# Decoder trunk on eight cores: shared transfers for the first two FFN 1 blocks, and weights cast from DRAM to DRAM ahead of use

## The chip, the cores and the metric

The kernel runs as one program on the eight cores of one Trainium2 chip. The cores exchange nothing; each works on its own 2048 prompt positions and its own 16 sample sequences. The metric is the device time of the slowest core in microseconds, the median of several runs. All rows below are from one profiled execution, on its slowest core, core 4.

## What is computed

One step of a decoder trunk of one layer, with a prompt group and a sample group that share all weights. Cut to what matters:

```
h = x + 1/2 * SwiGLU_1(rms(x))                       # FFN 1, 1024 -> 2816 -> 1024
z = rms(h) @ W_in -> q_A k_A v_A q_B k_B v_B gate_A gate_B
A: window attention over 128 keys, with sinks;  B: three dilations (1, 4, 16), 129 keys each, mixed by denominators
h = h + W_out( sigmoid(gate_A) * (o_A @ W_a) + sigmoid(gate_B) * (o_B @ W_b) )
h = h + CrossAttn(rms(h), memory keys / values)
h = h + 1/2 * SwiGLU_2(rms(h))                       # FFN 2, same sizes
y = rms_final(h);   k, v rows and memory k, v are outputs too
```

Inputs and outputs are float32 in DRAM; matrix products run in bf16.

## The kernel before

**Work lists.** A planner (`plan`) writes one list of steps. Each engine (PE, ACT, DVE, POOL, SP) walks this list in order and executes the steps that it has a part in, so the order on every engine, DMA issues included, is the order of the list. Semaphores between engines follow from the plan.

**First stage (`plan1`).** Eight blocks of 512 rows go through FFN 1: block 0 (`h3`, the last rows of the neighbour's part, the halo), blocks 1 to 4 (the own rows; block 1 has 640, with the sample rows as a fifth tile), and blocks 5 to 7 (the rest of the halo). For each block: 22 `gu` steps (gate and up product of 128 hidden columns, 16 matmuls of 128x512; block 1 has 16 more of 128 columns in each), the projection of the previous block (`qj`), and 6 `dn` steps (down product). Attention units of the previous block (S, T, V) stand between `gu` and `dn` steps. From block 6 on the cached attention of the samples takes these places.

**Last stage (`plan3`).** After the dilation-16 units and the gate products come four chunks c0 to c3 of the own rows. For each chunk: 22 `gu` steps of FFN 2, and between them the "chain" of the next chunk (`chain_at`: mixing of attention rows `mx`, branch products `br`, `out`, cross attention with `mq` and `mo`), then 6 `dn` steps.

**Norms.** `na` is ScalarE's Square with a sum (L1512) and POOL's two small operations (L1855, L1857), `nb` is VectorE's scaling (L1656), `nc` the transpose on PE (L1300) and its copy (L1663 or L1518).

**Weights.** Three slots of 1 MB (`wslot`), taken in turn by weight jobs. The first load of a job reads float32 and casts it on the way: only POOL's queue (software, q0) issues those (`pool_ahead`, L1839). Then SP (hardware queue, q1) stores the bf16 tile to a scratch in DRAM (L1941 or L1951), and later uses reload from there (L1945). A slot is free when the job three before has been used and its store has landed (`w_free`). FFN 1's `gu1` and `d1` weights are loaded with the cast twice, for block 0 and again for block 1, and stored from block 1. The weights of the last stage (gate, br, out, mq, mo, gu2, d2) are cast on their first use, in c0's time, and stored.

**Other transfers that the prediction names.** `o_kv` stores of new key and value rows (L1876, POOL), out of two staging tiles `st` that ScalarE fills anew (L1544, L1546); `cc`, 16 DRAM to DRAM casts of the memory caches (L2347, POOL), 1 MB of float32 read and 0.5 MB of bf16 written each; `ml`, loads of a tile's attention rows (L2757 and L2758, SP); `gl`, loads of stored gates (L2739, SP); `ld`, loads of rows of x (L1957, SP).

## Time and profile before

| what | value |
|---|---|
| median of 3 runs | 2711.98 us (2710.14 to 2725.19) |
| the profiled execution's own time | 2712.99 us |
| its span, core 4 (slowest) | 2711.5 us; the fastest core, core 6: 2678.9 us |
| PE busy | 2314.3 us, 85% of the span |
| DVE, ACT, POOL busy | 1209.4, 860.6, 393.2 us |
| DMA, mean over the span | 172 GB/s |
| stages of core 4, by PE's rows | first matmul of FFN 1 at 53.7, block 2 at 380.5, c0's FFN 2 at 1855.1, c1's at 2088.9, c2's at 2297.3 |

In the rows, a timeline row is: start, duration, engine, line, operation, output and input tiles, count, and in brackets the engine's idle time before it and what ended it. A row of waits is: us in total, times, longest. PE is the engine with least idle time, so its idle time is what can be won; idle time of another engine counts only where PE waits for it.

### The profile page before, as it was taken

How to read it: one execution, taken by the hardware profiler on the slowest of the kernel's cores; microseconds unless marked ns; L12 is line 12 of the kernel's file. 1: busy time of each engine (PE TensorE's matmuls, PEld its weight loads, DVE VectorE, ACT ScalarE, POOL GpSimd, SP SyncE). 2: the span in 40 equal slices, each digit the busy share in tenths (PEclk: the TensorE clock that was granted, in tenths of full speed). 3: DMA queues.
4: the chain of work that ended last, by engine and by line, in shares of the span. 5: the costliest groups of instructions: out<-in, count | busy, mean ns of one | idle time of the engine just before them, and what ended most of it. 6: DMA issues, size and time to landing. Idle time of an engine off the chain costs nothing.

```text
span 2711.5 us, 44562 instructions; the slowest of 8 cores (2678.9 to 2711.5 us)
## 1 busy us (share of the span) xinstructions
PE 2314.3 (85%) x13976; PEld 1153.4 (43%) x13976; DVE 1209.4 (45%) x2452; ACT 860.6 (32%) x2150; POOL 393.2 (15%) x815
## 2 busy tenths in 40 slices
PE   2999789799999999998988977777788689788996
PEld 1445344344444444444545433343343244344553
DVE  2334233355455455553454334434442543745341
ACT  1122122344344453443444354232031131124210
POOL 1010110111111111123344112111001000000100
PEclk9999899899999999999999998898899899899998
DMA  6989997655555545348678784669569534543432
GB/s 138 180 160 210 215 253 172 202 175 150 186 169 170 166 156 188 136 121 201 141 149 183 207 244 132 182 157 238 153 156 211 197 136 152 203 179 129 161 117 92
DMA packets 108817, 465.59 MB, mean 172 GB/s; under 512 B 21456, under 2 KB 34384, under 8 KB 73136
## 3 DMA queue, kind: packets, MB, share of 16 engines
q1 hardware_dynamic: 68192, 317.60, 34.5%
q0 software_dynamic: 40400, 145.15, 28.2%
q8 instruction: 122, 2.00, 0.3%
q14 instruction: 103, 0.84, 0.1%
HBM read 470.30 MB, written 102.31 MB: 211 GB/s over the span
## 4 chain that ended last, share of the span: by engine, by line
PE 56%; DMA 20%; issue 7%; DVE 7%; ACT 6%; SPq 2%; POOL 1%; DVEq 0%; ACTq 0%; POOLq 0%
PE ps L1314 20%; PE ps L1334 15%; DMA arena<-w_gu 6%; DMA wscr<-arena 4%; PE ps L1350 4%; PE ps L2476 2%; ACT arena L1612 2%; DMA o_kv<-arena 2%; PE ps L2433 2%; DMA arena<-wscr 2%; PE ps L1300 1%; DMA arena<-w_d 1%; SPq L2758 1%; DVE arena L1773 1%; DVE arena L1656 1%
## 5 line engine op out<-in xcount | busy, mean ns | idle before, releaser
L1314 PE MATMUL ps<-arena 128*128 128x512 bf16 x4224 | 972.0, 387 | 96.2 <-DMA arena<-w_gu 55.6
L1314 PEld LDWEIGHTS ps<-arena 128*128 128x128 bf16 x4224 | 409.1, 99 | 589.1 <-issue 150.0
L1334 PE MATMUL ps<-arena 128*128 128x512 bf16 x2200 | 494.8, 384 | 12.3 <-DMA arena<-w_d 12.1
L1672 DVE SCALAR_TENSOR_TENSOR arena<-arena,ps 128x512 f32<-128x512 f32 x264 | 181.3, 687 | 466.0 <-ACT arena L1525 466.0
L1334 PEld LDWEIGHTS ps<-arena 128*128 128x128 bf16 x2200 | 214.0, 99 | 271.4 <-issue 30.3
L1525 ACT ACTIVATE arena<-ps 128x512 f32<-128x512 f32 x264 | 158.1, 599 | 527.7 <-PE ps L1314 517.3
L1656 DVE SCALAR_TENSOR_TENSOR arena<-arena 128x1024 bf16<-128x1024 f32 (+1 forms) x136 | 173.7, 1281 | 225.4 <-POOL arena L1857 224.9
L1612 ACT ACTIVATE arena<-ps,arena 128x256 bf16<-128x256 f32 x384 | 176.9, 474 | 230.1 <-DVE arena L1773 230.1
L1678 DVE TENSOR_TENSOR arena<-ps,arena 128x512 bf16<-128x512 f32 x264 | 182.2, 690 | 62.9 <-PE ps L1314 52.9
L1512 ACT ACTIVATE arena<-arena 128x1024 bf16<-128x1024 f32 x136 | 143.1, 1053 | 174.5 <-DVE arena L1690 42.9
L1855 POOL TENSOR_SCALAR arena<-arena 128x1 f32<-128x1 f32 x136 | 27.2, 200 | 1048.9 <-ACT arena L1512 1041.5
L1350 PE MATMUL ps<-arena 128*128 128x512 bf16 (+1 forms) x680 | 162.8, 389 | 1.5 <-DMA arena<-w_hkv 0.8
L1773 DVE TENSOR_REDUCE arena<-ps 128x2 f32<-128x512 f32 x192 | 122.8, 684 | 68.2 <-PE ps L1434 38.2
L1300 PE MATMUL ps<-arena 128*128 128x128 bf16 x952 | 75.5, 227 | 69.3 <-DVE arena L1656 69.1
L1518 ACT ACTIVATE arena<-ps 128x1024 bf16<-128x1024 bf16 x59 | 60.4, 1024 | 227.4 <-PE ps L1300 227.3
L1690 DVE SCALAR_TENSOR_TENSOR arena<-ps,arena 128x512 f32<-128x512 f32 x100 | 68.3, 690 | 102.0 <-PE ps L1334 101.2
L2476 PE MATMUL ps<-arena 128*128 128x512 bf16 x408 | 96.0, 396 | 11.2 <-DMA arena<-w_out 5.8
L1300 PEld LDWEIGHTS ps<-arena 128*128 128x128 bf16 x952 | 63.7, 101 | 94.1 <-issue 76.5
L2433 PE MATMUL ps<-arena 128*128 128x512 bf16 x384 | 97.3, 407 | 5.8 <-ACT arena L1612 2.3
L1350 PEld LDWEIGHTS ps<-arena 128*128 128x128 bf16 x680 | 64.9, 100 | 71.4 <-issue 9.3
L1663 DVE COPY arena<-ps 128x1024 bf16<-128x1024 bf16 x60 | 41.1, 686 | 119.4 <-PE ps L1300 119.3
L1857 POOL TENSOR_TENSOR arena<-arena 128x1 f32<-128x1 f32 x136 | 87.6, 644 | 20.3 <-POOL arena L1855 0.8
(212 smaller groups left out, 2255.5 us busy)
## 6 DMA issues: line engine op xcount, KB each, us to landing
arena<-wscr SPq DMA_DIRECT2D x171, 1024.0 KB, 6.0
wscr<-arena SPq DMA_DIRECT2D x42, 1024.0 KB, 11.7
arena<-w_gu POOLq DMA_DIRECT2D x33, 1024.0 KB, 14.2
arena<-hs SPq DMA_DIRECT2D x30, 512.0 KB, 14.5
arena<-wscr SPq DMA_DIRECT2D x18, 768.0 KB, 4.5
arena<-w_d POOLq DMA_DIRECT2D x12, 1024.0 KB, 12.2
arena<-xo SPq DMA_DIRECT2D x17, 512.0 KB, 13.6
hs<-arena POOLq DMA_DIRECT2D x17, 512.0 KB, 9.2
```

Of the source, the lines that this page charges most:

```text
L1300: ins = e.transpose(out=self.psb(f)[:, k * 128:(k + 1) * 128], in_=u[:, k * 128:(k + 1) * 128], identity=self.identb)
L1314: ins = e.matmul(self.ps[f.i][:, 0:512], lhsT=wv[:, w, k, col], rhs=self.uT1[:, k, 0:512], start=(k == 0), stop=(k == 7))
L1334: ins = e.matmul(self.ps[f.i][:, :], lhsT=self.hT[:, s.f0 + k, x * 128:(x + 1) * 128], rhs=wv[:, k, :], start=(s.part == 0 and k == 0), st ...
L1350: ins = e.matmul(self.ps[f.i][:, 0:nw], lhsT=self.uTm[:, k, n.col:n.col + 128], rhs=wv[:, k, :], start=(k == 0), stop=(k == 7))
L1525: e.activation(out=t[:, 0:512], in_=self.ps[s.g.i][:, :], func=AF.Tanh, scale=0.5).then_inc(self.free[s.g.i], 1)
L1612: ins = e.activation(out=P[:, h * 256:(h + 1) * 256], in_=self.ps[f.i][:, (h % 2) * 256:(h % 2) * 256 + 256], func=AF.Exp, bias=ost[:, k, ...
L1656: e.scalar_tensor_tensor(out=self.x[n.t.slot] if n.gain == GFINAL else self.u[n.i % 2], in0=self.x[n.t.slot], scalar=self.rs[:, n.i % 8:n. ...
L1672: e.scalar_tensor_tensor(out=t[:, 0:512], in0=t[:, 0:512], scalar=1.0, in1=self.ps[g.i][:, :], op0=ALU.add, op1=ALU.mult).then_inc(self.fr ...
L1678: e.tensor_tensor(out=self.hT[:, s.f, 0:512], in0=self.ps[u.i][:, :], in1=t[:, 0:512], op=ALU.mult).then_inc(self.free[u.i], 1)
L1773: e.tensor_reduce(out=out, in_=self.ps[f.i][:, :].rearrange("p (h k) -> p h k", h=2), axis=AX.X, op=ALU.max, negate=True).then_inc(self.s_ ...
L2433: ins = e.matmul(self.ps[f.i][:, :], lhsT=wv[:, s.w, k, col], rhs=b.uTp[:, k, 0:512], start=(k == 0), stop=(k == 7))
L2476: ins = e.matmul(self.ps[f.i][:, :], lhsT=act[:, k, x * 128:(x + 1) * 128], rhs=wv[:, k, :], start=(k == 0), stop=(k == s.kc - 1))
```

## The change

- **Blocks 0 and 1 interleaved** (`first_two`): each `gu1` weight job is loaded once and used by both blocks, block 0 running three or four `gu` steps ahead. Block 0 has its own transposed input and hidden tiles (`uTb`, `hTb`) in memory that is used later. Then come the down products of both (`down_block`), with the norms of block 2 and of block 0 between them, the projection of block 0 and the memory's products.
- **Start**: POOL issues the first two weight loads when the second tile of x has landed, before the norms' small operations; block 1's rows are loaded after the first weights; masks, rope table, sinks and the memory's rows come later. The first nine norms write their squares to tiles of their own (`junk`), so that ACT doesn't wait for `u`. Four more x slots.
- **Down and last-stage weights** (`PRE`) are cast from DRAM to DRAM in halves of 64 rows (`wc`, `pool_wc`), 72 of them on POOL's queue: 12 while blocks 0 and 1 run their `gu` steps, then 11 in the `gu` and 4 in the `dn` steps of each of blocks 2 to 5. All uses of these weights are plain loads by SP from the `wpre` tensors. Each waits for a PE result of the step before it in the list (`filled`).
- **Key stores** (`o_kv`, `o_mem`) are issued by SP.
- **Last stage**: the gates' loads (`gl`) move from step -4 of a chain to step 3, the x rows from step 4 to 6; the rows to be mixed in c2 and c3 (`ml`) are loaded in the `dn` steps of c0 and c1, one tile for each.

The diff, cut to its core:

```diff
+PRE = (("d1", 6), ("gate", 4), ("br", 4), ("out", 2), ("mq", 1), ("mo", 2), ("gu2", 11), ("d2", 6))
...
-        j.passing = name in ("gu1", "d1") and (name, g) not in self.passed
-        j.first = j.passing or (name, g) not in self.scr
+        j.pre = name in dict(PRE)
+        j.first = not j.pre and (name, g) not in self.scr
...
+    def first_two(self, h, o):
+        self.step("const").at = 0
+        self.plan_load(h)
+        self.plan_load(o)
+        for n in self.norm1(h):
+            self.plan_na(n)
+        for n in h.n1:
+            self.plan_nb(n)
+            self.plan_nc(n)
+        n = self.norm1(o)
+        for f in range(4):
+            self.plan_gu(h, f, "gu1")
+            for x in ((0,), (1,), (2, 3), (4,))[f]:
+                self.plan_na(n[x])
+                if x:
+                    self.plan_nc(n[x - 1])
+                self.plan_nb(n[x])
+        self.plan_nc(n[4])
+        for f in range(NF):
+            self.plan_gu(o, f, "gu1")
+            self.plan_memory(f)
+            if f in (1, 3, 4, 6, 8, 9, 11, 12, 14, 16, 17, 19):
+                self.plan_wc(o.gu[-1].u)
+            if f % 2 and f + 4 < NF:
+                self.plan_gu(h, f + 3, "gu1")
+                self.plan_gu(h, f + 4, "gu1")
...
+        self.first_two(bl[0], bl[1])
+        self.plan_load(bl[2])
+        self.down_block(bl[0], self.norm1(bl[2]))
+        self.down_block(bl[1], self.normm(bl[0]))
+        self.plan_qkv(bl[0])
...
+                if b.i >= 2 and f % 2 == 0:
+                    self.plan_wc(b.gu[-1].u)
...
-        if f == 4 and not first:
+        if f == 6 and not first:
             self.plan_load3(b)
-        if f == -4 and not first:
+        if f == 3 and not first:
             self.plan_gl(b, (0, 1, 2))
...
-            if f == -4:
+            if f == -4 and b.c < 2:
                 self.plan_ml(b, x)
...
                     self.plan_dn(b, half, part, "d2")
+                    if c < 2 and 1 <= k <= len(self.blocks3[c + 2].idx):
+                        o = self.blocks3[c + 2]
+                        self.plan_ml(o, k - 1)
+                        o.ml[k - 1] = self.mls[-1]
...
+        e.wait_ge(self.s_x[self.blocks[0].tiles[1].slot], 16)
+        self.pool_ahead(e, self.pl.jobs[0], 2)
...
+    def pool_wc(self, e, s):
+        name, g = CASTS[s.n // 2]
+        n = KCS[g % 3] * 512 if name in ("d1", "d2") else WSHAPES[name][1]
+        r = slice(64 * (s.n % 2), 64 * (s.n % 2) + 64)
+        self.filled(e, s.after)
+        e.dma_start(out=self.wpre[name][g, r, 0:n], in_=self.w[name][g, r, 0:n]).then_inc(self.s_dc[g // 3] if name == "d1" else self.s_lc, 16)
```

How the order moves, at three places.

POOL at the start of the program, before (L1839 is the weight load, L1855 and L1857 the norms' small operations):

```order
L1822 DMA arena<-ident 128x128
L1823 DMA arena<-masks 128x2048
L1824 MEMSET arena 128x8
L1855 TENSOR_SCALAR arena<-arena 128x1
L1857 TENSOR_TENSOR arena<-arena 128x1
...
L1839 DMA arena<-w_gu 128x4096 x11
L1839 DMA arena<-w_d 128x4096 x2
```

And of the change (L1927 is the weight load, L1943 and L1945 the small operations, L2446 the new cast):

```order
L1901 DMA arena<-ident 128x128
L1902 MEMSET arena 128x8
L1927 DMA arena<-w_gu 128x4096 x2
L1943 TENSOR_SCALAR arena<-arena 128x1
L1945 TENSOR_TENSOR arena<-arena 128x1
...
L1915 DMA arena<-masks 128x2048
L2446 DMA wpre_d<-w_d 16x16384
L1927 DMA arena<-w_gu 128x4096
L2446 DMA wpre_d<-w_d 16x16384
L1927 DMA arena<-w_gu 128x4096
```

Two weight loads now stand ahead of the norms' operations (six pairs before, none now), and halves of the down weights stand between the later ones. The cast has the same form, 16x16384, as the `cc` casts have.

The first projection of own rows (block 1), POOL before:

```order
L1839 DMA arena<-w_in 128x4096 x2
L2347 DMA cmvb<-cmv 16x16384
L1839 DMA arena<-w_in 128x4096
L1876 DMA o_kv<-arena 128x512 x5
L1839 DMA arena<-w_in 128x4096
L1876 DMA o_kv<-arena 128x256 x3
```

SP at the same place in the change (L2048 stores a loaded weight tile, L1964 is the key store, L2042 a weight reload):

```order
L2042 DMA arena<-wscr 128x4096 x9
L2048 DMA wscr<-arena 128x4096
L1964 DMA o_kv<-arena 128x512 x5
L2048 DMA wscr<-arena 128x4096
L1964 DMA o_kv<-arena 128x256 x5
L2042 DMA arena<-wpre_d 128x4096
```

The key stores leave the queue of the casting loads and stand in SP's, behind one weight store each time.

SP at the border from c0's down products to c1's FFN 2, before:

```order
L1951 DMA wscr<-arena 128x4096
L1945 DMA arena<-wscr 128x4096
L1951 DMA wscr<-arena 128x3072
L2739 DMA arena<-sgd 128x5120
L2739 DMA arena<-sgd 128x2048
L2739 DMA arena<-sgd 128x1024
L2757 DMA arena<-ob_d 128x3x264
L2758 DMA arena<-oa_d 128x512
```

And of the change (L2865 and L2866 are `ml`, L2847 is `gl`):

```order
L2865 DMA arena<-ob_d 128x3x264
L2866 DMA arena<-oa_d 128x512
L2042 DMA arena<-wpre_gu 128x4096
L2865 DMA arena<-ob_d 128x3x264
L2866 DMA arena<-oa_d 128x512
L2042 DMA arena<-wpre_gu 128x4096 x3
L2847 DMA arena<-sgd 128x5120
L2847 DMA arena<-sgd 128x2048
```

Before, three gate loads and four pairs of `ml` stood ahead of the reload that c1's third weight job needs; now the pairs alternate with the reloads, and the gates' loads follow three of them.

## Rows read from the trace of the kernel before

**Rows 1.** Waits of PE over the whole span: us in total, times, longest.
```profile
PE ps L1300 <- DVE arena L1656: 69.1, 23, 22.6
PE ps L1314 <- DMA arena<-w_gu: 55.6, 15, 11.1
```

**Rows 2.** Timeline from the start to the first matmul of FFN 1.
```profile
17.43 1.28 ACT L1512 ACT_TABLE_LOAD   x1 [17.43 <-DMA arena<-xh]
...
40.70 1.68 POOL L1839 DMA_DIRECT2D arena<-w_gu  x3
...
53.69 8.97 PE L1314 MATMUL ps<-arena 128*128 128x512 bf16 x32 [10.33 <-DMA arena<-w_gu]
```

**Rows 3.** Timeline of PE, four weight jobs of block 1 (loads and their stores).
```profile
236.08 3.61 PE L1314 MATMUL ps<-arena 128*128 128x512 bf16 x16 [0.73 <-DMA arena<-w_gu]
...
276.50 3.61 PE L1314 MATMUL ps<-arena 128*128 128x512 bf16 x16 [1.65 <-DMA arena<-w_gu]
```

**Rows 4.** Windows: PE, PEld, DVE, ACT, POOL busy, clock, DMA share, GB/s.
```profile
250.00:300.00 50.00, 39.91 (x278) 21.79 (x275) 18.44 (x61) 10.63 (x28) 5.35 (x10) 1.00 0.98 213
```

**Rows 5.** Waits of PE, window 0 to 316.
```profile
PE ps L1314 <- DMA arena<-w_gu: 20.2, 11, 10.3
```

**Rows 6.** Timeline of PE, memory's products and block 1's down product.
```profile
300.33 3.36 PE L2501 MATMUL ps<-arena 128*128 128x512 bf16 x8 [4.04 <-DMA arena<-w_mk]
...
327.64 10.26 PE L1334 MATMUL ps<-arena 128*128 128x512 bf16 x40 [3.11 <-DMA arena<-w_d]
...
346.03 1.01 PE L1300 MATMUL ps<-arena 128*128 128x128 bf16 x8 [8.12 <-DVE arena L1656]
```

**Rows 7.** Timeline of PE, block 1's projection (transposes of keys and queries, L1365).
```profile
486.17 0.48 PE L1365 MATMUL ps<-arena 128*128 128x128 bf16 x3 [16.73 <-DVE arena L1725]
...
504.31 0.37 PE L1365 MATMUL ps<-arena 128*128 128x128 bf16 x2 [6.17 <-DVE arena L1716]
```

**Rows 8.** Tile o_kv, window 440 to 520: who waited, and landing times.
```profile
  ACT arena L1544: 22.1, 2
...
DMA to landing us min/median/max: 2.0/4.1/19.2
```

**Rows 9.** Waits of PE, window 520 to 1200 (three more own projections).
```profile
PE ps L1365 <- DVE arena L1716: 9.3, 6, 1.9
PE ps L1365 <- DVE arena L1725: 5.9, 2, 5.0
```

**Rows 10.** DMA, window 600 to 800: POOL's queue, and issues with us to landing.
```profile
q0 software_dynamic: 2142, 9.35, 18.3%
...
arena<-wscr SPq DMA_DIRECT2D x20, 1024.0 KB, 5.3
cmvb<-cmv POOLq DMA_DIRECT2D x4, 512.0 KB, 7.5
...
cmkb<-cmk POOLq DMA_DIRECT2D x3, 512.0 KB, 7.8
```

**Rows 11.** DMA, window 900 to 1100: POOL's queue, without such casts.
```profile
q0 software_dynamic: 1856, 5.54, 7.4%
```

**Rows 12.** Timeline of PE, last-stage weights at first use before c0's FFN 2.
```profile
1746.30 4.85 PE L2453 MATMUL ps<-arena 128*128 128x512 bf16 x12 [7.03 <-DMA arena<-w_br]
...
1773.52 8.75 PE L2476 MATMUL ps<-arena 128*128 128x512 bf16 x32 [4.36 <-DMA arena<-w_out]
...
1830.95 6.06 PE L2476 MATMUL ps<-arena 128*128 128x512 bf16 x16 [4.37 <-DMA arena<-w_mo]
```

**Rows 13.** Timeline of PE, c0 and c1: starts of FFN 2, and one stall.
```profile
1855.13 19.73 PE L1314 MATMUL ps<-arena 128*128 128x512 bf16 x80 [1.05 <-DVE arena L1663]
...
2088.88 7.07 PE L1314 MATMUL ps<-arena 128*128 128x512 bf16 x32
...
2124.07 6.27 PE L1314 MATMUL ps<-arena 128*128 128x512 bf16 x16 [19.28 <-DMA arena<-wscr]
...
2297.29 13.98 PE L1314 MATMUL ps<-arena 128*128 128x512 bf16 x64
```

**Rows 14.** Timeline of SP's queue, the gates' loads and the reload at c1's start.
```profile
2092.25 1.74 SPq L2739 DMA_DIRECT2D arena<-sgd  x3
...
2111.90 1.68 SPq L1945 DMA_DIRECT2D arena<-wscr  x3
```

**Rows 15.** Timeline of PE, c2's start: first mixed row tile awaited.
```profile
2320.45 0.80 PE L2518 MATMUL ps<-arena 128*128 128x128 bf16 x6 [9.19 <-DVE arena L2626]
```

More of the change, by code:

```diff
@@ L277, in memory3 @@
         h = self.hT.rearrange("p f t -> p (f t)")
+        self.at = self.o_KA
+        self.x += [c(4096, F32) for _ in range(XT)]
+        assert self.at <= self.o_Q
+        self.at = self.o_K16
+        self.hTb = c(22528).rearrange("p (f t) -> p f t", f=NF)
+        self.uTb = c(8192).rearrange("p (k t) -> p k t", k=8)
+        assert self.at <= self.end1
         self.at = self.o_Q
@@ L348, in semaphores @@
         self.s_cc = sem("memory_cast")
+        self.s_dc = [sem("down_weights_cast%d" % i) for i in range(2)]
+        self.s_lc = sem("late_weights_cast")
         self.s_mskc = sem("memory_mask")
@@ L391, in plan_na, with plan_nb, before @@
         n.i = len(self.norms)
+        n.early = n.i < 9
+        if n.i >= 2 and self.norms[n.i - 2].uT is not None and not n.early:
+            self.plan_nc(self.norms[n.i - 2])
+        self.norms.append(n)
+        self.step("na").n = n
+    def plan_nb(self, n):
         if n.i >= 2 and self.norms[n.i - 2].uT is not None:
             self.plan_nc(self.norms[n.i - 2])
-        self.norms.append(n)
-        n.old = self.norms[n.i - 2].tr if n.i >= 2 else None
-        self.step("na").n = n
-    def plan_nb(self, n):
         self.step("nb").n = n
+    def before(self, n):
+        return self.norms[n.i - 2].tr if n.i >= 2 else None
     def plan_nc(self, n):
@@ L411, in plan_gu @@
         s.b, s.f, s.jj = b, f, f % 2
-        if s.jj == 0:
+        if b.i == 1 and wname == "gu1":
+            b.job = self.blocks[0].jobs[f // 2]
+        elif s.jj == 0:
             b.job = self.pl.job(wname, f // 2, 4096)
+            b.jobs.append(b.job)
         s.job = b.job
@@ L593, in plan @@
         self.at_T, self.at_V = [None, None], None
-        self.xfree = [(i, []) for i in range(XS)]
+        self.xfree = [(i, []) for i in [*range(XS, XS + XT), *range(XS)]]
+        self.ncast = 0
         self.kvb_user = [None] * 5
@@ L602, in plan @@
         self.nsg = 0
-        self.step("const")
         self.plan1()
@@ L645, in sample_slot, with plan_memory @@
             self.slot_sample()
-    def plan_memory(self):
-        self.memn = []
-        for x in range(2):
-            t = Rec()
-            t.src, t.row = self.xm, 128 * x
-            t.slot, t.after = self.xfree.pop(0)
-            t.nload = self.pl.nth(("x", t.slot))
-            self.step("ld").t = t
+    def plan_memory(self, f):
+        if f == 1:
+            self.step("const").at = 1
+            self.memn, self.memt = [], []
+            for x in range(2):
+                t = Rec()
+                t.src, t.row = self.xm, 128 * x
+                t.slot, t.after = self.xfree.pop(0)
+                t.nload = self.pl.nth(("x", t.slot))
+                self.step("ld").t = t
+                self.memt.append(t)
+        if f in (6, 8):
+            x = f // 2 - 3
+            t = self.memt[x]
             n = self.new_norm(t, GMEMKV, self.MU, 128 * x, [(self.s_x[t.slot], 16 * t.nload)])
@@ L1653, in dve_nb @@
         e.wait_ge(self.s_rstd, n.i + 1)
+        if n.early and n.i >= 2:
+            self.filled(e, self.before(n))
         i, k = n.gs
@@ L1938, in sp_ahead @@
             if j.first:
-                if j.store and j.name in ("gu1", "d1"):
+                if j.store and j.name in ("gu1",):
                     e.wait_ge(self.s_w[j.slot], j.ready)
@@ L1943, in sp_ahead @@
                 self.w_free(e, j)
-                e.wait_ge(self.s_ws[j.origin.slot], j.origin.store)
-                e.dma_start(out=self.wslot[j.slot][:, 0:j.n], in_=self.wscr[j.origin.i][:, :]).then_inc(self.s_wr[j.slot], 16)
+                if j.pre:
+                    if j.name == "d1":
+                        e.wait_ge(self.s_dc[j.g // 3], 16 * 6)
+                    else:
+                        e.wait_ge(self.s_lc, 32 * (len(CASTS) - 6))
+                    src = self.wpre[j.name][j.g, :, 0:j.n]
+                else:
+                    e.wait_ge(self.s_ws[j.origin.slot], j.origin.store)
+                    src = self.wscr[j.origin.i][:, :]
+                e.dma_start(out=self.wslot[j.slot][:, 0:j.n], in_=src).then_inc(self.s_wr[j.slot], 16)
     def sp_keep(self, e, j):
-        if j.first and j.store and j.name not in ("gu1", "d1") and j.i not in self.kept:
+        if j.first and j.store and j.name not in ("gu1",) and j.i not in self.kept:
             self.kept.add(j.i)
@@ L1954, in sp_ld @@
         t = s.t
+        if t is self.blocks[1].tiles[0]:
+            self.wjob(e, self.pl.jobs[0])
         for w in t.after:
```

178 lines of the change are left out of this document (97 added, 81 removed).

## The prediction

> **What bounds the kernel now.** I read the shares of busy time first: PE is busy 2314.3 us of 2711.5, so at most some 400 us can be won, and only where PE stands idle. The second view is PE's waits over the span [rows 1]: the two largest groups are norms (69.1 us) and casting weight loads (55.6 us in 15 waits). The third is the timeline, which puts them in places. At the start PE does its first FFN 1 matmul at 53.69 [rows 2]; in blocks 0 and 1 the DMA engines are busy to 0.98 [rows 4] and PE waits for w_gu 20.2 us in all, 10.3 of them in that first wait [rows 5]; in the middle, blocks 2 to 5, PE hardly waits; in the last stage it waits wherever a weight is used for the first time [rows 12] and where SP's list is blocked [rows 13, 14]. So the bound is PE's own work in the middle, and the delivery of weights at both ends. The change moves no matmul away; all it can give back is idle time and the slowness after it (sixteen matmuls last 6.27 us behind a stall [rows 13] against 3.61 in a stretch with short ones [rows 3]).
>
> **1. Start of the program.** Now the first Square waits for x until 17.43, POOL goes through six norms before it issues the weights at 40.70, and the first matmul comes 13.0 us later [rows 2]. After, POOL issues two weight loads when the second tile of x is there. SP's transfers in front of that shrink from about 5 MB (x, memory rows, two gains, rope, masks) to 2.6 MB (one gain, four tiles), so x lands at roughly 17.4 x 2.6/5 = 9 to 11 us. Weights issued then land in at most the 13.0 us of now, at 23. Four norms are done by about the same time, since ACT no longer waits for `u`. First matmul at 23, bounds 18 (a load that nothing delays) and 31 (x no earlier than now, plus 13.0): gain 53.7 - 23 = **31 us** (23 to 36).
>
> **2. The shared gate and up steps.** A weight job now feeds two `gu` steps of block 0, 32 matmuls, and two of block 1. In block 1, four jobs take 276.50 - 236.08 = 40.4 us, 10.1 each, with waits of 0.7 to 1.7 in each [rows 3], so 8.8 us of work. PE needs 6.9 (13.98 for 64 less 7.07 for 32, [rows 13]) + 8.8 = 15.7 us for a shared job. What must move in that time: the cast load and its store, which [rows 3] show together at 10.1 us with the engines full; 12/11 of a casting half; and in the first jobs x rows. The price of a half: in 600 to 800 POOL's queue takes 18.3% of 200 us = 36.6 us with seven `cc` casts in it [rows 10], and 7.4% = 14.8 us in 900 to 1100 without them [rows 11]; (36.6 - 14.8)/7 = 3.1 us of all engines each. Sum 10.1 + 3.4 = 13.5 us, and in the first jobs seven tiles of x and memory rows more, 0.5 MB each: under 15.7 on average, near it at first. By bytes it is tighter: load and store are 3.15 MB in 10.1 us, 312 GB/s; a shared job moves 3.15 + 1.7 MB and some 0.4 MB of x, 5.25 MB, 16.8 us, which is 1.1 above PE's 15.7, 12 us over eleven jobs. Between the two I take 9 us of waits (2 to 20). They replace the 9.9 us that are left of the 20.2 [rows 5]. **-1 us** (-8 to +10).
>
> The Trainium skill, "DMA: Bandwidth & Descriptors", section Specifications, gives the HBM limit of a core, when both of a pair stream, as about 358 GB/s. With it the 5.25 MB would be an estimate of 14.7 us, and the waits of this step nought, not 9. Rows 3 show 312 GB/s with the queues full, so the row is what I use.
>
> **3. Down products and memory.** The down weights become plain loads of 1 MB: SP's reloads land in 5.3 us [rows 10], against 7.07 us of PE for each. The wait for w_d of 3.11 and the 1.5 us of slow matmuls in that row (10.26 for 40, where 8.8 is the pace of 7.07 for 32) go; so does the 8.12 us wait for a norm, whose x now is loaded long before [rows 6]. The memory's weights are still cast as they are used, its 4.04 stays. **-12 us** (-6 to -18).
>
> **4. Block 1's projection.** PE waits 16.73 and 6.17 [rows 7]. The chain behind it: PE waits for VectorE, that for ScalarE, and ScalarE 22.1 us for a staging tile whose store took up to 19.2 us to land [rows 8], on POOL's queue with three casting loads and a cast ahead. On SP's queue one plain store of 1 MB is ahead. In the three later own projections, where no casting load is in the way, PE waits 9.3 + 5.9 = 15.2, 5 each [rows 9]. So 22.9 becomes 5 to 12: **-15 us** (-5 to -20). For the other four projections: a weight reload now stands ahead of the first key store where a cast could before; taken as 0, within 3 us each.
>
> **5. The 60 casts in blocks 2 to 5.** 3.1 us each is 186 us of the engines over about 700 us, 0.27 of them, on top of the half that is used. They are hidden behind PE as long as a reload, 5.3 us now [rows 10], lands within the two jobs ahead of it, 14 us and more. POOL waits for PE in each `wc`, but what is queued behind it (norm operations, attention stores) waits for later PE results anyway. What is late next would be the stores of attention rows on the same queue. **+6 us** (0 to +25).
>
> **6. Last-stage weights before c0.** Waits of 7.03, 4.36 and 4.37, and slow matmuls behind them: 4.85 for 12 (2.6 at pace), 8.75 for 32 (7.07), 6.06 for 16 (3.6) [rows 12], 15.8 + 6.4 = 22. Plain loads land in 5.3 and are asked for two jobs ahead. **-21 us** (-14 to -28).
>
> **7. c0's FFN 2.** Same PE work as c1's, but every weight is cast and stored on first use. c0 takes 2088.88 - 1855.13 = 233.8; c1 takes 2297.29 - 2088.88 = 208.4, and without its stall of 19.28 and the 2.7 us of slow matmuls behind it 186.4 [rows 13]. c0 as c1: -47. But c1's `ml` burst still stands at c0's start, four pairs, 2 MB, ahead of the third reload. At c1's start seven transfers, 4 MB, hold SP from 2092.25 to 2111.90 [rows 14] and cost 19.28; half of it costs 0 to 8, I take 5. **-42 us** (-28 to -49).
>
> **8. c1's start.** Gates at step 3 and one `ml` per down step: the 19.28 and 2.7 go; the gates' 2 MB now stand before one reload in mid-chunk, 0 to 6 us. **-20 us** (-12 to -24).
>
> **9. c2's start.** The mixed rows are in place: the wait of 9.19 goes [rows 15], small ones behind it partly. **-10 us** (-4 to -14).
>
> Sum: -31 - 1 - 12 - 15 + 6 - 21 - 42 - 20 - 10 = -146. Against the profiled execution's own 2712.99 (1 us above the median of the runs, which is the same) that is 2567. The span's ends don't change.
>
> **The rivals.**
> - **The DMA engines are the bound in the first 250 us and the casts press in the middle.** For it: 0.98 busy [rows 4], and the price by bytes. Against: the spacing, and PE's nearly idle-free middle. Steps 2, 3 and 5 at their bad ends: +11, +6, +19 = 2603.
> - **SP's list is the new bound in the last stage.** All weights now go through it, in order behind `ml`, `gl` and `ld`, and the 19.7 us of [rows 14] show that issuing those blocks it. Steps 6 to 8 at their bad ends: +7, +14, +8, 2596.
> - **Slower: the casts hold up reloads in blocks 2 to 5.** The other steps gain 152; to end 14 above the time of now, the 60 casts would have to cost PE 166 us, 2.8 us each, which needs reloads that land in about 14 + 2.8 us where they take 5.3, on engines filled to 0.8. With 3.5 us each: 2771. The point from which it decides is engines full for the whole of blocks 2 to 5.
> - **The change does more**: every step at its good end, that is waits gone and slowness with them: -36 - 8 - 18 - 20 - 28 - 49 - 24 - 14 and 0 for the casts = 2516.
>
> **How the numbers follow.** My forecast, 2567, own range 2535 to 2595: 0.66. The first rival 0.12, the second 0.10, more gain 0.09, slower 0.03. The range reaches to the first two rivals and most of the last: 2522 to 2612. Faster by over 0.5% (about what a measurement of this kernel can tell from no change, 14 us): 0.95; within it 0.02; slower 0.03.
>
> **What would show it.** First FFN 1 matmul near 23; DMA share 0.85 to 1.0 until 200 with waits for w_gu of 20 us at most in that stage; block 2's first `gu` step near 337 (380.5 less 44); no wait over 10 us in block 1's projection; reloads in 600 to 1000 landing in 6 to 9 us and PE busy 95% there; c0's and c1's FFN 2 both within 184 to 200 us; no wait of PE over 8 us for a last-stage weight. It is wrong if x lands no earlier, if PE waits for w_gu at each job, or if the last stage's waits return under the name of wpre.

## The result, and the profile after

| | before | after |
|---|---|---|
| median | 2716.24 us (4 runs, 2710.14 to 2725.19) | 2690.15 us (4 runs, 2680.07 to 2952.48) |
| ratio of the comparable runs | | 0.9887, 95% interval 0.986 to 0.9914 |
| profiled execution: time, span, slowest core | 2712.99, 2711.5, core 4 | 2680.07, 2678.5, core 3 |

Forecast were 2567 us and a range of 2522 to 2612. The sign was right, the size was not: 1.1% faster instead of 5.4%. (In some executions the cores of a die run at a lower granted clock, as in the one of 2952.48 us, and no comparison uses them.)

The starts of each stage's `gu` and `dn` matmuls on PE give this table for the slowest core of each profile. It is the view that places the missing 113 us (2680 measured in the profiled execution, 2567 forecast). In the `gu` steps and the projection of blocks 2 to 5 the eight cores of the profile after differ by up to 13 us, so where a reading hangs on less, the median of the eight is given beside it.

| stretch | before | after | change | forecast |
|---|---|---|---|---|
| start to block 2's first `gu` step | 380.5 | 331.9 | -48.6 | -44 |
| block 2's `gu` steps | 79.8 | 120.0 | +40.2 | |
| block 1's projection | 67.7 | 68.8 | +1.1 | -15 |
| `gu` steps of blocks 3, 4, 5 | 98.7, 98.8, 98.4 | 114.7, 124.0, 103.7 | +46.5 | |
| rest of blocks 2 to 5 (down products, three projections) | 257.6 | 263.0 | +5.4 | |
| blocks 2 to 5 without block 1's projection | | | +92.1 | +6 |
| block 5's `dn` steps to the first gate product | 461.9 | 458.7 | -3.2 | 0 |
| first gate product to c0's FFN 2 | 311.7 | 288.2 | -23.5 | -21 |
| c0's FFN 2 | 233.8 | 190.1 | -43.7 | -42 |
| c1's `gu` steps | 168.6 | 159.9 | -8.7 | -20 |
| c2's `gu` steps | 206.8 | 208.2 | +1.4 | -10 |

The start, ScalarE's first row and PE's first two kinds of work. The first Square stands at 8.61 instead of 17.43, and the first product of FFN 1 stands at 22.43 where it stood at 53.69 [rows 2]. What it waits for last is the copy of a transposed norm on ScalarE, and no longer the weights:

```profile
8.61 1.28 ACT L1588 ACT_TABLE_LOAD   x1 [8.61 <-DMA arena<-xh]
```
```profile
14.43 1.01 PE L1373 MATMUL ps<-arena 128*128 128x128 bf16 x8 [14.43 <-DVE arena L1732]
...
22.43 9.27 PE L1387 MATMUL ps<-arena 128*128 128x512 bf16 x32 [1.26 <-ACT arena L1594]
```

PE's waits from 0 to 332 (us in total, times, longest) answer to [rows 5]. The wait for w_gu has gone from 20.2 us to 3.1:

```profile
PE ps L1373 <- DVE arena L1732: 24.1, 7, 14.4
...
PE ps L1387 <- DMA arena<-w_gu: 3.1, 2, 2.9
```

The stretches show where it went wrong. Columns as in [rows 4]; from the top: the shared `gu` steps, both blocks' down products and the memory, block 2's `gu` steps, block 4's, block 5's:

```profile
50.00:200.00 150.00, 145.65 (x891) 74.82 (x892) 60.51 (x112) 29.69 (x60) 11.51 (x23) 0.99 0.92 178
200.00:304.00 104.00, 104.00 (x578) 50.94 (x577) 30.58 (x45) 15.79 (x28) 9.19 (x19) 1.00 0.51 148
332.00:452.00 120.00, 83.04 (x394) 37.39 (x393) 38.18 (x52) 21.78 (x36) 17.19 (x36) 0.86 0.94 180
774.00:898.00 124.00, 103.15 (x645) 49.21 (x644) 57.20 (x99) 47.69 (x138) 20.80 (x41) 0.90 0.94 186
984.00:1088.00 104.00, 98.50 (x647) 48.17 (x646) 57.29 (x100) 47.60 (x138) 18.55 (x37) 0.98 0.86 199
```

In block 2, PE worked 83 of 120 us with the DMA engines at 0.94 and a mean granted clock of 0.86. What it waited for there is a weight reload. The chain of waits (start, us, what) has two of them and then the first key store:

```profile
346.48 33.46 DMA arena<-wscr
...
390.35 28.79 DMA arena<-wscr
...
457.29 28.75 DMA o_kv<-arena
```

The reloads had landed in 5.3 us in [rows 10]. The transfers issued in the window of block 2's `gu` steps (window 332 to 452; last number: us from issue to landing):

```profile
q0 software_dynamic: 1461, 11.35, 65.6%
...
arena<-wscr SPq DMA_DIRECT2D x9, 1024.0 KB, 23.7
wpre_gate<-w_gate POOLq DMA_DIRECT2D x8, 512.0 KB, 18.6
arena<-w_in POOLq DMA_DIRECT2D x3, 1024.0 KB, 20.7
hs<-arena POOLq DMA_DIRECT2D x5, 512.0 KB, 15.1
cmkb<-cmk POOLq DMA_DIRECT2D x3, 512.0 KB, 12.8
cmvb<-cmv POOLq DMA_DIRECT2D x3, 512.0 KB, 21.0
wscr<-arena SPq DMA_DIRECT2D x1, 1024.0 KB, 19.4
wpre_br<-w_br POOLq DMA_DIRECT2D x3, 192.0 KB, 14.0
```

The same window of the kernel before, 380 to 460, is a row that the prediction should have read and did not. The engines were already busy to 0.80:

```profile
380.00:460.00 80.00, 79.05 (x396) 36.70 (x393) 37.92 (x53) 21.17 (x35) 8.63 (x19) 1.00 0.80 204
```

In blocks 3 and 4 a longer path joins the direct one. Waits over 774 to 898, all engines: VectorE waits for a store of attention rows to land, ScalarE for VectorE, PE for ScalarE; and once PE waits for a reload, as in block 2:

```profile
ACT arena L1688 <- DVE arena L1852: 39.0, 11, 12.6
...
DVE arena L1852 <- DMA ob_d<-arena: 10.3, 2, 7.7
PE ps L1387 <- ACT arena L1688: 9.0, 3, 8.3
PE ps L1387 <- DMA arena<-wscr: 7.5, 1, 7.5
```

### The profile page after: what moved, and what is told of

Read it like the earlier page. It is cut to its first block, busy times and chain, and to the rows that moved or that the text cites. A ratio compares the mean times of both kernels' runs of the same rounds, so it can differ in the third digit from the quotient of the medians.

```text
span 2678.5 us, 44616 instructions; the slowest of 8 cores (2653.1 to 2678.5 us)
## 1 busy us (share of the span) xinstructions
PE 2318.3 (87%) x13976; PEld 1154.9 (43%) x13976; DVE 1208.8 (45%) x2450; ACT 861.2 (32%) x2152; POOL 383.0 (14%) x796
## 4 chain that ended last, share of the span: by engine, by line
PE 62%; DMA 14%; DVE 8%; issue 8%; ACT 6%; POOL 1%; DVEq 0%; ACTq 0%; POOLq 0%; SPq 0%
PE ps L1387 23%; PE ps L1407 18%; DMA arena<-wscr 4%; PE ps L1423 4%; PE ps L2582 3%; DMA ob_d<-arena 3%; DMA o_kv<-arena 2%; ACT arena L1688 2%; PE ps L2539 2%; PE ps L1373 1%; PE ps L1394 1%; DVE arena L1732 1%; DVE arena L1852 1%; DVE arena L1748 1%; DMA arena<-wpre_gu 1%
## 5 line engine op out<-in xcount | busy, mean ns | idle before, releaser
L1943 POOL TENSOR_SCALAR arena<-arena 128x1 f32<-128x1 f32 x136 | 26.4, 194 | 1223.4 <-ACT arena L1588 1211.7
L1945 POOL TENSOR_TENSOR arena<-arena 128x1 f32<-128x1 f32 x136 | 90.8, 668 | 20.8 <-POOL arena L1943 1.6
L1739 DVE COPY arena<-ps 128x1024 bf16<-128x1024 bf16 x58 | 39.8, 686 | 112.6 <-PE ps L1373 112.6
```

## The experiments

All times are of the slowest core. "Span" is the profiled one's; the ratio is to the kernel before, with its 95% interval; it is "none" where too few executions could be compared. The groups of stretches are those of the table above.

| run | span | ratio | `gu` of blocks 2, 3, 4, 5 | gates to c0's `dn` | c1, c2 `gu` |
|---|---|---|---|---|---|
| before | 2711.5 | 1 | 79.8, 98.7, 98.8, 98.4 | 498.3 | 168.6, 206.8 |
| after | 2678.5 | 0.9887 (0.986 to 0.9914) | 120.0, 114.7, 124.0, 103.7 | 438.5 | 159.9, 208.2 |
| 1 no late casts | 2588.4 | 0.9571 (0.9484 to 0.9658) | 81.5, 98.8, 98.8, 98.5 | 443.5 | 158.3, 210.2 |
| 2 keys on GpSimd | 2678.9 | 0.9874 (0.978 to 0.9969) | 118.5, 107.3, 115.2, 103.3 | 446.7 | 161.6, 213.0 |
| 3 cast on first use | 2656.0 | none | 85.3, 99.0, 98.7, 98.4 | 490.9 | 160.3, 214.0 |
| 4 spread | 2627.1 | 0.9715 (0.9594 to 0.9837) | 80.9, 98.7, 98.7, 98.3 | 444.5 | 159.9, 208.2 |
| 5 quarter of the bytes | 2596.0 | none | 88.4, 99.3, 99.5, 98.1 | 443.1 | 157.9, 214.1 |
| 6 attention rows on SyncE | 2653.8 | none | 114.7, 109.6, 119.0, 98.1 | 433.6 | 155.0, 210.2 |
| 7 spread, late | 2642.6 | 0.9776 (0.9737 to 0.9815) | 82.1, 98.6, 98.7, 99.4 | 483.4 | 164.6, 207.2 |
| 8 and final norms | 2645.0 | 0.9762 (0.9724 to 0.98) | 87.0, 98.4, 98.4, 99.3 | 493.9 | 156.1, 206.8 |
| 9 placed | 2614.1 | 0.9649 (0.9598 to 0.9699) | 80.9, 98.5, 98.8, 98.1 | 457.9 | 156.7, 204.6 |
| 10 placed, rows on SyncE | 2614.3 | 0.9626 (0.9582 to 0.967) | 89.2, 98.5, 98.4, 99.7 | 453.0 | 157.6, 207.1 |
| 11 spread, rows on SyncE | 2608.2 | 0.9631 (0.9583 to 0.9679) | 87.7, 98.7, 98.7, 98.3 | 437.0 | 153.7, 201.1 |
| 12 no late casts, keys on GpSimd | 2583.7 | 0.9585 (0.955 to 0.9621) | 84.1, 98.7, 98.6, 98.3 | 442.1 | 153.6, 203.5 |

**1. Without the late casts.**

```diff
-        if self.ncast < 2 * len(CASTS):
+        if self.ncast < 12:
...
-                        e.wait_ge(self.s_lc, 32 * (len(CASTS) - 6))
-                    src = self.wpre[j.name][j.g, :, 0:j.n]
+                    src = self.wpre["d1"][j.g if j.name == "d1" else (0, 1, 3, 4)[j.g % 4], :, 0:j.n]
```

> The changed kernel without its 60 late casts (the halves of all weights but the down projections of FFN 1); the last stage's weight loads read the same number of bytes from the four full groups of down weights already cast, so the outputs of the last stage are not the reference's. Theory A (the casts in the gate/up steps of blocks 2 to 5 hold back weight reloads and attention-row stores): block 2's gate/up steps go from 120.0 us back to about 80, those of blocks 3, 4 and 5 from 114.7, 124.0 and 103.7 to about 98 each, the total to about 2600 (2690 less 40, 16, 25, 5 and the 6 of the projections). Rival B (the new start leaves the memory work, norms and key stores of block 1 to stand in block 2's way, whatever is cast): block 2 stays near 120 and the total at 2650 or above.

2588.4 us of span, 90.1 less than the changed kernel, and the `gu` stretches of blocks 3 to 5 are back at their lengths of before. Block 2's is nearly so: over the eight cores its median is 85.7 us, against 79.1 before and 120.1 in the changed kernel, so the late casts make 34 of its 41 us (for the rest see run 12). Block 4's `gu` steps here (711 to 810: the window's row, then its reloads) can be laid beside the row for 774 to 898 above:

```profile
711.00:810.00 99.00, 96.84 (x648) 47.74 (x647) 57.06 (x99) 48.27 (x138) 14.92 (x30) 1.00 0.57 175
```
```profile
q0 software_dynamic: 1280, 5.67, 21.4%
...
arena<-wscr SPq DMA_DIRECT2D x10, 1024.0 KB, 5.1
```

In the changed kernel GpSimd's queue held 61.4% of the engines over 124 us there, and a reload took 16.4 us:

```profile
q0 software_dynamic: 1616, 11.44, 61.4%
...
arena<-wscr SPq DMA_DIRECT2D x10, 1024.0 KB, 16.4
wpre_gu<-w_gu POOLq DMA_DIRECT2D x11, 512.0 KB, 11.6
...
```

So with eleven casts more the queue took 0.614 x 124 - 0.214 x 99 = 54.9 us more of all engines, 5.0 a cast, where [rows 10] and [rows 11] had given 3.1. (The queue's other transfers are the same in both windows; how much of the 54.9 is their own lengthening isn't told apart.)

**2. Keys, values and memory rows stored by GpSimd.** The entries `qj` and `mk` move from SyncE's table of steps back to GpSimd's.

> The changed kernel with the stores of keys, values and memory rows issued by GpSimd again, and nothing else. In the changed kernel the first landings in block 1's projection took 28.75 us behind 1 MB weight stores. If the landing is set by the bytes in flight (theory A), it stays above 20 us and the projection at 68 to 70 us, the total within 10 us of 2690. If the place on SyncE's queue is what delays it, the landing falls below 10 us, the projection from 68.8 to about 50, and the total to about 2670. If SyncE did shield them from the casts, the total rises by 10 us or more, to 2700 or above.

The total and the slowest core's projection (69.9 us) stay: none of the three large effects. The longest landing of a key store is 19.5 us, just under the 20 that was expected at the least, where SyncE's took 28.75; counted from the issue, that is no measure of what PE waits. The effect on PE shows over the eight cores: the projection's median is 69.9 us here (67.1 to 71.6), 64.3 in the changed kernel (59.2 to 68.7) and 67.9 before, so on SyncE the key stores do cost PE some 5 to 6 us less there, and the slowest core hides it. Over the eight cores, block 2's first `gu` step to block 5's down steps takes 768 us in the median here and 778 in the changed kernel, so differences of 10 us between two profiles in that stretch aren't read into anything below.

**3. Last-stage weights cast on first use.**

```diff
-PRE = (("d1", 6), ("gate", 4), ("br", 4), ("out", 2), ("mq", 1), ("mo", 2), ("gu2", 11), ("d2", 6))
+PRE = (("d1", 6),)
```

> The changed kernel in which only the down weights of FFN 1 are cast ahead; all weights of the last stage are cast by the load of their first use, as before, and stored for the later chunks. So steps 5 to 9 of the prediction are undone, and steps 1 to 4 stay. Theory A: the middle gets its 85 us back (block 2's gate/up steps near 80) and the last stage gives back the 75 us that it had gained, total about 2675 to 2685. If the casts cost little and the start was the trouble (rival B), the total is 2690 plus 75, about 2765.

The span is 2656.0: 22.5 below the changed kernel, and 19 below the low end that was expected. Blocks 2 to 5 are well again, and the last stage gives back 52.4 before c0's down steps, 13.4 in them (53.2 against 39.8) and 5.8 in c2. The early casts bought less than they cost. (There is no ratio for this run; the stretches carry the reading.) The low end was missed because the middle gave back 97 us (794.2 to 696.9), not 85.

**4. Spread.**

```diff
-                if b.i >= 2 and part:
-                    self.plan_wc(b.gu[-1].u)
+                if b.i < 7:
+                    self.plan_wc(b.gu[-1].u, self.pl.jobs[-2] if k else None)
...
-                if b.i >= 2 and f % 2 == 0:
+                if b.i == 5 and f % 4 == 3 or b.i >= 6 and f % 2 == 0:
```

> The changed kernel with the same 60 casts at other places: none in the gate/up steps of blocks 2, 3 and 4; one behind each down step of blocks 0 to 6, each waiting for the down step before it (42), five in the gate/up steps of block 5, eleven in those of block 6 and the last two in block 7's. Theory A: the loss in blocks 2 to 5 goes (86 us), nothing comes in the down steps where 4 casts each cost nothing (49 us each before and after), and blocks 6 and 7 lose some 5 to 10 us, total about 2605 to 2620. Rival C (a cast costs its bytes wherever it stands, 1.5 us each): no change, 2690.

2627.1, a little above the expected range, and 1.7% better than the changed kernel by the two ratios. The same 60 casts: 24 behind the down steps of blocks 2 to 5 and five in block 5's `gu` steps cost nothing. Twelve behind the down steps of blocks 0 and 1 cost 14.2 us (103.3 for 89.1) and eleven in block 6's `gu` steps about 16. In blocks 0 and 1 PE now waits for the down weights themselves:

```profile
PE ps L1407 <- DMA arena<-wpre_d: 9.2, 3, 4.1
```

The engines' time agrees with which of the down steps were free. The first row is run 1's over the down steps of blocks 0 and 1, the other two over those of blocks 2 and 5, all without late casts:

```profile
218.00:307.00 89.00, 89.00 (x465) 42.32 (x463) 24.58 (x32) 12.91 (x21) 8.69 (x18) 1.00 0.57 152
...
476.00:525.00 49.00, 48.51 (x300) 23.84 (x300) 22.53 (x40) 18.39 (x58) 4.12 (x10) 1.00 0.48 148
...
1029.00:1078.00 49.00, 48.18 (x299) 23.83 (x300) 22.54 (x41) 17.97 (x58) 4.11 (x10) 1.00 0.41 133
```

Blocks 0 and 1: 0.57 x 89 = 51 us. Eight of the 12 casts are of 512 KB and four (`br`) of 192, together 9.5 whole ones, and at 3.1 to 5.0 each they add 29 to 48: 80 to 99 us of engines in 89, and the stretch came to 103.3. Block 5: 0.41 x 49 = 20, and the five whole casts issued in it add 16 to 25: 36 to 45 in 49, and it stayed at 49. Block 2's casts are mostly small ones, and it stayed too.

**5. A quarter of the bytes.** `n = n // 4` for each late cast, and the loads as in run 1.

> The changed kernel with all 60 late casts issued where they were, but each over a quarter of its columns (the weight loads of the last stage read the down weights, as in the run without late casts, so its outputs are not the reference's). Theory A in the form 'bytes': block 2's gate/up steps go from 120.0 us to 85 to 90 (a quarter of the 38.5 that the casts cost there remains), block 4's from 124.0 to about 105, the total to about 2610 to 2620. Rival ('each cast costs by being there': its wait on GpSimd's list and its place on the queue ahead of the attention rows): block 2's and 4's steps stay above 110, the total above 2660.

2596.0: 82.5 of the 90.1 us are back though all 60 are issued at their old places. The total lies below its range (2610 to 2620), block 4 at 99.5 where 105 was expected: a quarter of the bytes cost almost nothing there. Nor is it the number of packets, which didn't fall with the bytes: GpSimd's queue moved 1914 in block 2's `gu` steps here and 1461 in the changed kernel. It is the bytes.

**6. Attention rows stored by SyncE.** The entry `V` moves from GpSimd's table to SyncE's.

> The changed kernel with the stores of attention rows issued by SyncE instead of GpSimd, so that they no longer stand behind the casts on one queue. Theory 'queue': in blocks 3 and 4, where VectorE waited for these stores (12.6 us in three waits in block 3), the gate/up steps fall from 114.7 and 124.0 to about 100 to 105 each, the total to 2640 to 2660, and block 2, which has no such stores, stays at 120. Theory 'bytes': the stores land as late from the other queue, blocks 3 and 4 within 5 us of before; the weight reloads behind them on SyncE's list may start later, total 2680 to 2710.

2653.8, inside the range of the theory "queue". I don't take it, since the blocks that it named don't bear it out: 109.6 and 119.0 where about 100 to 105 was expected, and over the eight cores block 4's median is 118.5 us, in the changed kernel 118.2. VectorE's waits for these rows in block 4 (766 to 885) are still 8.2 us in two:

```profile
DVE arena L1852 <- DMA ob_d<-arena: 8.2, 2, 8.1
```

Block 2's first `gu` step to block 5's down steps is 769 us in the median of the cores, and run 2, which doesn't touch these rows, has 768. Whatever the queue order adds there is within that scatter, 10 us, beside 80 for the casts (778 less run 1's 698). It is worth something later: from the gates to c0's `dn` steps the median of the cores falls from 437.5 to 432.2, between runs 9 and 10 from 452.0 to 446.8, and between runs 4 and 11 from 439.4 to 430.7. What is won in that place wasn't looked into.

**7. Spread, with the casts of FFN 2's weights in the last stage.** As run 4, with none in blocks 0, 1 and 6's `gu` steps; 13 of gate/up weights behind attention units and the 12 of the down weights in c0's mixing, each kind with a semaphore of its own.

> The 60 late casts placed where the DMA engines are lightly used: one behind each down step of blocks 2 to 6 (30), five in block 5's gate/up steps, 13 in the attention units of the last stage and the 12 of its down weights in c0's mixing; gate, gate/up and down weights wait each for their own casts. None in blocks 0 and 1 and none in block 6's gate/up steps, where 12 cost 14 us and 11 cost 16 in the spread run. Theory A with the rule 'a cast is free where the engines are busy under about 0.6': blocks 0 and 1's down steps back to 89 us, block 6 to the c0 gates back to 460 us, total 2590 to 2600. Rival: the casts in c0's stage, where PE waits already, cost what was saved, total 2615 to 2630.

The rival: block 5's `dn` steps to the gates are back at 459.6, but the gates to c0's `dn` steps take 483.4. PE's waits over 1500 to 1830, first of this run, then of run 1, which had 443.5:

```profile
PE ps L2548 <- DMA arena<-wpre_gate: 32.4, 4, 14.6
PE ps L1570 <- DVE arena L1875: 19.1, 6, 4.2
PE ps L1379 <- DVE arena L1738: 14.8, 8, 4.6
```
```profile
PE ps L1564 <- DVE arena L1869: 24.9, 6, 5.9
PE ps L1373 <- DVE arena L1732: 12.4, 6, 4.6
PE ps L2622 <- DVE arena L2730: 7.4, 4, 2.9
```

The mean share had been 0.50 over these 330 us without casts, and taken over all of them 25 casts seemed to have room. But eight of them were issued within 100 us, where the loads of the gate products stand too. The first row is run 1's over that stretch, without casts, the second this run's; below them a gate weight's load in each:

```profile
1489.00:1589.00 100.00, 78.50 (x543) 38.36 (x541) 44.53 (x76) 54.76 (x150) 19.90 (x40) 0.93 0.64 203
```
```profile
1500.00:1600.00 100.00, 67.81 (x421) 32.15 (x420) 33.22 (x57) 43.58 (x113) 19.74 (x39) 0.86 0.84 206
```
```profile
arena<-wpre_d SPq DMA_DIRECT2D x7, 1024.0 KB, 8.4
```
```profile
arena<-wpre_gate SPq DMA_DIRECT2D x6, 1024.0 KB, 24.3
```

64 us of engines and 25 to 40 for eight casts are 89 to 104 in 100: the sum of run 4, taken over the right stretch, gave warning. It is the prediction's own mistake again, a mean over a stretch that is too long. The other 17 casts had more room, and what they cost isn't told apart.

**8. Final norms one per step.**

```diff
...
-                if prev and f < 2:
-                    for t in prev.tiles[2 * f:2 * f + 2]:
-                        self.plan_final(t)
+                if prev and f and f <= 4:
+                    self.plan_final_end(prev.tiles[f - 1])
+                if prev and f < 4:
+                    self.plan_final(prev.tiles[f], True)
```

> The run before with one edit more: the final norms of a finished chunk, which stood as four in the first two gate/up steps of the next one, are spread one per step, each product one step behind its square, so that VectorE does not wait for GpSimd in the middle of its list. Theory D (steps 8 and 9 of the prediction missed because the wait for the weight reload at c1's start was followed by VectorE's list, in which the final norms stand ahead of the evacuations and the mixing): PE's waits for the mixed rows at c1's and c2's starts, 10.8 and 13.7 us in four each, fall below 5, total 10 to 20 us less than the run before. Rival: the chain from ScalarE's exponentials sets these waits and not the norms; within 4 us of the run before.

As a whole no difference can be seen, since c0's stretch took 493.9 us for 483.4 with the same edits in it. In its own place c1's `gu` steps fell from 164.6 to 156.1, c2's only from 207.2 to 206.8. Run 12 is the cleaner test.

**9 to 11. Versions built from the above.** Run 9: 30 casts behind the down steps of blocks 2 to 6, eleven in block 5's `gu` steps, five in block 4's, two in block 7's down steps, and 12 in c0's `gu` steps, with run 8's norms. Run 10: with run 6's edit too. Run 11: run 4 with the edits of 6 and 8.

> The 60 casts by the room that the runs so far showed: 30 behind the down steps of blocks 2 to 6 (0 to 4 us in the spread runs), 11 in block 5's gate/up steps (5 us in the changed kernel) and 5 in block 4's, two behind block 7's down steps, and the 12 of the last stage's down weights in c0's FFN 2 gate/up steps, where the DMA engines were busy 0.37 of the time; with the final norms spread. By theory A: up to the gates 10 us above the run without late casts, the gates to c0's down steps back from 483 us to about 445 to 450, total 2585 to 2600. Rival: c0's FFN 2, whose weight loads come every 14 us, does not carry 12 casts either and loses over 20 us: 2620 or above.

> The run before with the attention rows' stores on SyncE. In the changed kernel that edit gave 25 us (2655 against 2680 of the profiled runs), of which 16 lay in blocks 3 to 5 where casts stood ahead of the rows on GpSimd's queue. If the gain came from the casts ahead on the queue, it is now small, 0 to 8 us; if SyncE is the better place for these rows in any case, it is 15 us or more.

> The spread run (12 casts in the down steps of blocks 0 and 1, 11 in block 6's gate/up steps) with the rows on SyncE and the final norms spread. By theory A its 14 and 16 us of loss at those two places stay, the norms give 8 to 13 us in c1 and c2: 2605 to 2615, 10 to 20 above the placed runs. Rival: the losses in block 6 came from the queue order on GpSimd, where cache loads for the samples stand behind casts, and go with the rows: 2595.

Medians of 2616.89, 2610.04 and 2609.85 us, ratios whose intervals overlap: three ways to the same 3.6%, all better than both kernels. Run 9 missed its range (2585 to 2600): c0's `gu` steps took 170.2 us for 150.3, so the 12 casts, 11 whole ones, cost 20 there, though the sum was well below the length: 0.37 x 150 = 56 us, and 34 to 55 for the casts, 90 to 111 in 150. PE waits for reloads, and within 20 us the engines are nearly full (rows of run 9; run 1 has 0.57 at most in such 20 us):

```profile
PE ps L1396 <- DMA arena<-wpre_gu: 19.3, 3, 10.2
```
```profile
1816.00:1836.00 20.00, 12.45 (x61) 5.44 (x60) 13.93 (x37) 4.08 (x8) 0.99 (x2) 0.85 0.92 174
```

So loads that come in bursts can be held up where the sum over the stretch has room. Run 10's total can't be told from run 9's. In run 11 block 6's stretch still takes 480.0 us for 460, so that the attention rows stood behind casts on GpSimd's queue was not its cause.

**12. Run 1 with the keys on GpSimd and the norms spread.**

> The run without late casts (the last stage reads the down weights in place of its own, so its outputs are not the reference's), with two edits in places far apart: keys, values and memory rows stored by GpSimd again, and the final norms spread in the last stage. Block 1's projection took 59.8 us without casts, 67.7 before the change, 68.8 after it. If the move to SyncE was worth anything by itself (step 4 of the prediction), it goes up to 65 us or more; if the casting weight loads of that projection's own weights on GpSimd do not matter to the key stores, it stays within 3 us of 59.8. Theory D: c1's and c2's gate/up steps, 158.3 and 210.2 us there, fall by 5 to 8 each; without it they stay within 2.

Block 1's projection takes 68.7 us for 59.8: with no casts in the way the move to SyncE is worth 9 us on the slowest core, and 7.5 in the median of the cores (67.5 and 60.0). Block 2's `gu` steps go the other way, 80.0 us in the median for run 1's 85.7, so the move seems to cost there most of what it gives in the projection, and that may be the part of block 2's loss that run 1 left (one profile of each; which store holds up which reload wasn't looked at). c1's and c2's `gu` steps fall by 4.7 and 6.7. PE's waits for the mixed rows over c2's `gu` steps were 16.0 us in five in run 1 and are 11.1 in four:

```profile
PE ps L2622 <- DVE arena L2730: 16.0, 5, 7.8
```
```profile
PE ps L2627 <- DVE arena L2735: 11.1, 4, 3.4
```

## Why the prediction was wrong

**Step 5, the 60 casts, is the step that failed:** +92 us where it said +6 (0 to +25). Two of its terms fell, and with them the price.

- *"0.27 of them, on top of the half that is used."* The 60 casts were averaged over 700 us, and the half came from 600 to 1200. Block 2's `gu` steps weren't in it: no attention units, a job of PE every 7.2 us, engines already at 0.80. The sum to be made there was 0.80 x 80 = 64 us of engines plus 11 casts, three of them of 192 KB, so 9.1 whole ones. At 3.1 us each that is 92 us in 80, which is a warning, and 120.0 was measured. At 5.0 it is 110.
- *"A reload, 5.3 us now, lands within the two jobs ahead of it, 14 us."* In block 2 it took 23.7 us in the median (33.46 and 28.79 where PE waited), in block 4 16.4. Landing time isn't a constant to which something is added; it was three to nearly five times as long at a share of 0.94 as in the rows at 0.57.

The price of 3.1 us was taken where the engines had room; the same bytes took 5.0 of engine time in a full stretch. This matters as much as the mean. For block 4 the sum that could be made beforehand is 0.57 x 99 + 11 x 3.1 = 91 us in 99, and for block 3 (8.4 whole casts) 0.62 x 99 + 26 = 87 in 99: no warning, and the two lost 41 us. With 5.0 block 4 comes to 111 for the measured 124.0, but that price was read in this very stretch. So the sum would have found block 2 ahead of the run, and not blocks 3 and 4. (Counting all 60 casts as whole ones went the other way: by their sizes they are 52, which at 3.1 is 161 us and not 186.)

Over blocks 2 to 5 and the projections the 60 casts cost 100 us on the slowest core (run 1 to changed kernel, 694.3 to 794.2), 1.7 each: nought behind a down step of blocks 2 to 5, 3.5 in block 2. The mechanism was named as the slower rival, with the point "engines full for the whole of blocks 2 to 5". They were full in the `gu` steps of blocks 2, 3 and 4 only, which is why it took back 92 of the 125 us that the other steps gained, and not all. It had a chance of 0.03; its condition should have been checked stretch by stretch.

Is the limit the engines or the memory? For an estimate I took what moved in the two windows above, a transfer across a border by the part of its time inside (21.6 and 22.4 MB at the destination, where the packets have 21.5 and 23.0), a cast three times (twice its listed size read, once written) and a w_in load twice. Block 2's then come to about 37 MB in 120 us, 306 GB/s; block 4's to about 38 MB in 124 us, 303 GB/s, with the share at 0.94 in both. That is close to the rate of [rows 3], 312. The Trainium skill, "HBM Reference", Specifications (TRN2), gives each core of a streaming pair about 358 GB/s; an estimate by that page is 103 us for block 2, which took 120.0, and 105 for block 4, which took 124.0. The measured rates stay below the page's in both. No run separates the engines from the memory.

**Step 1** (-31): first FFN 1 product at 22.43, and 23 was forecast. The weights had landed by 21, within the 13.0 us allowed; the norms, said to be done by about the same time, came last by little. **Steps 2 and 3** (-1, -12): together with step 1 -48.6 for -44. Step 2's waits were 3.1 us and not 9. The Trainium skill, "DMA: Bandwidth & Descriptors", Specifications, has the limit by which none was to come. The trace agrees with it but doesn't test it against the 312 GB/s of [rows 3]: four shared jobs from 77.08 to 141.02 took 16.0 us each, with 4.85 MB of load, store and cast, 303 GB/s, so there PE could set the pace under either.

**Step 4** (-15): missed, for two reasons. The staging tile's store still took 28.75 us to land in the changed kernel, behind block 2's backlog of transfers, and on GpSimd's queue (run 2) 19.5. And without casts the move gave 8 to 9 us, not 15 (over the eight cores with the casts 3.6, from 67.9 to 64.3): with it the longest landing in run 1 is still 21.5 us (PE waits 14.6), with 1 MB stores and loads of w_in in flight.

**Steps 6 and 7** (-21, -42): -23.5 and -43.7. Reading c0 as "c1 without its stall" held: 186.4 and the 5 for `ml` make 191.4, and it took 190.2; run 1 has 190.2 us for c0 as the changed kernel has 190.1.

**Step 8** (-20): -8.7. The 19.28 us for the reload [rows 13] went, but a wait for VectorE's mixed rows took its place, 10.8 us in three. **Step 9** (-10): +1.4. The wait of [rows 15] was put down to the load of the rows, and it was VectorE's list: with the rows loaded far ahead it is still 13.7 us in four. VectorE's timeline at c1's start shows what stands ahead of the mixing (L2716 to L2732), final norms that each wait for GpSimd:

```profile
2068.09 1.28 DVE L1732 SCALAR_TENSOR_TENSOR arena<-arena 128x1024 f32<-128x1024 f32 x1 [0.49 <-POOL arena L1945]
2071.70 1.28 DVE L1732 SCALAR_TENSOR_TENSOR arena<-arena 128x1024 f32<-128x1024 f32 x1 [2.33 <-POOL arena L1945]
...
2075.58 1.28 DVE L1732 SCALAR_TENSOR_TENSOR arena<-arena 128x1024 f32<-128x1024 f32 x1 [1.21 <-POOL arena L1945]
2079.17 1.28 DVE L1732 SCALAR_TENSOR_TENSOR arena<-arena 128x1024 f32<-128x1024 f32 x1 [2.30 <-POOL arena L1945]
```

Spreading them gave 5 and 7 us (run 12), of waits for mixed rows that were 10.6 and 16.0 in run 1. What makes the rest wasn't tried.

The sum of the missed terms: 86 (casts), 16 (projection), 11 and 11 (c1, c2) = 125, less 5 at the start, 4 in steps 6 and 7 and 3 in blocks 6 and 7: the 113 us.

## What to carry to other kernels

Before adding background transfers, take the DMA share window by window and add the new engine time to each stretch that will carry them. In these runs PE waited wherever the sum came near the stretch's length, and a mean over a long stage hid it. But a sum below the length is no promise: blocks 3 and 4 lost 41 us at 0.9 of it by the price known beforehand, and c0 lost 20 us at 0.6 to 0.7, with loads that come in bursts. Count transfers by their bytes, not by their number. A price per transfer is valid at the load at which it was read, and so is a landing time. And where a wait on a load is to be removed, read the list of the engine that works between the load and PE: it may be the next to end last.

## What the runs showed of the hardware

A DRAM to DRAM cast of 1 MB of float32 into 0.5 MB of bf16 took 3.1 us of all 16 engines at a share of about 0.5 to 0.6, and 5.0 at 0.94. Counting what is read and written in DRAM, blocks 2 and 4 moved 306 and 303 GB/s at 0.94, and 312 stood in [rows 3]. A 1 MB reload from DRAM to the slots landed in 5.1 us at 0.57, 9.6 at 0.91 (block 2 in run 1) and 23.7 at 0.94, where 66% of the engines' time was the cast queue's. The granted clock followed: 1.00 in block 2 of run 1 with PE busy 78 of 81 us (the row below), 0.86 with PE busy 83 of 120 and gaps of 19.13 and 14.33 us; sixteen matmuls of 128x512 took 6.14 us behind the first gap, 3.62 elsewhere:

```profile
380.18 6.14 PE L1387 MATMUL ps<-arena 128*128 128x512 bf16 x16 [19.13 <-DMA arena<-wscr]
...
393.96 3.62 PE L1387 MATMUL ps<-arena 128*128 128x512 bf16 x16
```
```profile
335.00:416.00 81.00, 78.02 (x392) 36.30 (x390) 37.02 (x51) 21.80 (x36) 10.73 (x23) 1.00 0.91 226
```
